# State-space scan by halves and segments, and experts' rows fetched by an indirect DMA, in a two-layer encoder kernel

## What was changed

1. The states are laid out in two halves of four channel tiles. VectorE starts on a half as soon as its inputs are there, steps through two segments of 16 chunks side by side (15 steps a half in place of 30 for all), and then adds the first segment's last state, times powers of the transition, to the second segment's 15 later chunks (8 operations of 480 elements a partition). GpSimd prepares these powers.
2. The y tiles of the first half follow that half's states. The table for GELU is loaded ahead, and VectorE makes the high copies of the last four y tiles.
3. The rows of experts 2 to 8 (and of the turn behind them) are fetched from a copy of x_tok in DRAM by an indirect DMA of GpSimd. After chunk 7 of each expert TensorE multiplies the one-hot matrix with the token numbers, ScalarE copies the indices out, and ahead of the last down projection 8 transposes stand in for the 32 matmuls. TensorE's loop over chunks becomes two loops.

```diff
@@ -39,11 +39,13 @@
 TURNS = 1 + NE + NOV
+MID = 8
 ALPHA = (2.0 * 2) ** 0.25
...
 POOL_W1 = 3
+SEG = 16
 L, NC, CG, PS = 8, 32, 16, 64
...
@@ -146,6 +149,8 @@
+        got = mem[:, R * ITEM + 2 * PER * ITEM + 2 * KT * P:][:, 0:D]
+        got_i = sbuf("got_i", [1], U32)
         y_hi = nc.alloc_sbuf_tensor_at("y_hi", [P, 2, D // 2], F32R, offset=xT_base + 24 * P)
@@ -238,16 +243,20 @@
         glu_l = [over_mem(f"glu_l{i}", i * ITEM, [ITEM]) for i in range(GLU_ITEMS)]
-        S = r(NC + 1, 2, 2, 2 * HT)
-        SR = U.rearrange("z a b -> z (a b)").rearrange("z (n r t) -> z n r t", n=NC, r=2)
-        glu_h = [over_mem(f"glu_h{x}", r.at + x * ITEM, [ITEM]) for x in range(2)]
-        pd = sg[:].rearrange("z a b -> z (a b)")[:, 0:16 * HT].rearrange("z (o i t) -> z o i t", o=2, i=2)
+        S = r(2, NC + 1, 2, 2, HT)
+        SR = U.rearrange("z a b -> z (a b)").rearrange("z (h n r t) -> z h n r t", h=2, n=NC, r=2)
+        glu_h = [over_mem("glu_h1", r.at, [ITEM])]
+        A8 = r(2, 2, SEG, 2, HT)
+        fix = r(SEG - 1, 2 * HT)
+        glu_h.insert(0, over_mem("glu_h0", r.at, [ITEM]))
+        pd = sg[:].rearrange("z a b -> z (a b)")[:, 0:16 * HT].rearrange("z (o s i t) -> z o s i t", o=2, s=2, i=2)
...
         q_d = dram("q_d", (KT, L * 2 * PR, 2, P))
+        xs_d = dram("xs_d", (SEQ, D))
         w1_d = dram("w1_d", (KT, P, 16 * P))
...
@@ -520,9 +530,27 @@
             pool.wait_ge(s["t_out"], 16 * L * KT)
+            pool.wait_ge(s["ffn_tile"], MT)
+            for x in range(2):
+                pstep(pool.tensor_copy(A8[:, :, x, 0], a8[:, :, x, 0]))
+            for lo in (1, 2, 4, 8):
+                n = min(lo, SEG - 1 - lo)
+                a_r, a_i = (A8[:, :, x, 0:n].rearrange("z h m d t -> z h m (d t)") for x in range(2))
+                m_r, m_i = (A8[:, :, x, lo - 1].rearrange("z h d t -> z h (d t)").unsqueeze(2)
+                            .to_broadcast([P, 2, n, 2 * HT]) for x in range(2))
+                o_r, o_i = (A8[:, :, x, lo:lo + n].rearrange("z h m d t -> z h m (d t)") for x in range(2))
+                f = fix.rearrange("z a b -> z (a b)")[:, 0:n * 4 * HT].rearrange("z (h m t) -> z h m t", h=2, m=n)
+                pstep(pool.tensor_tensor(o_r, a_r, m_r, ALU.mult))
+                pstep(pool.tensor_tensor(f, a_i, m_i, ALU.mult))
+                pstep(pool.tensor_tensor(o_r, o_r, f, ALU.subtract))
+                pstep(pool.tensor_tensor(o_i, a_r, m_i, ALU.mult))
+                pstep(pool.tensor_tensor(f, a_i, m_r, ALU.mult))
+                pstep(pool.tensor_tensor(o_i, o_i, f, ALU.add))
+            pool.sem_inc(s["a8_ok"], 1)
             ln_params(2)
...
+            pool.dma_start(xs_d.rearrange("(m p) d -> p m d", p=P), x_tok[:]).then_inc(s["xs_out"], 16)
             for m in range(MT):
@@ -554,7 +582,22 @@
             pstep(pool.tensor_scalar(posx[:, :, 1 + NE:TURNS], posx[:, :, 1 + NE:TURNS], -float(P), None, ALU.add))
-            pool.tensor_copy(over_i[:], nf[:, 0:2 + NOV]).then_inc(s["over_ok"], 1)
+            pstep(pool.tensor_copy(over_i[:], nf[:, 0:2 + NOV]))
+            pool.sem_inc(s["over_ok"], 1)
+
+            def fetch(turn):
+
+                pool.wait_ge(s["got_ok"], turn)
+                pool.indirect_dma_start(got, None, xs_d, bass.IndirectOffsetOnAxis(got_i[:], 0)
+                                        ).then_inc(s["got_in"], 16)
+
+            pool.wait_ge(s["xs_out"], 16)
+            for turn in range(1, 1 + NE):
+                fetch(turn)
+            n_over = pool.value_load(over_i[0:1, 0:1], min_val=0, max_val=NOV)
+            for i in range(NOV):
+                with pool.If(n_over > i):
+                    fetch(i + (1 + NE))
@@ -593,7 +636,7 @@
-        def swiglu_pe(pe, turn, after_first, before_last):
+        def swiglu_pe(pe, turn, after_first, at_mid, before_last):
             n = turn * NCH
@@ -601,10 +644,13 @@
             turn_h(pe, n + 1)
-            with pe.Fori(2, NCH) as c:
-                gate_up(pe, c + n)
-                down(pe, c + (n - 1), False, False)
-                turn_h(pe, c + n)
+            for lo, hi in ((2, MID), (MID, NCH)):
+                with pe.Fori(lo, hi) as c:
+                    gate_up(pe, c + n)
+                    down(pe, c + (n - 1), False, False)
+                    turn_h(pe, c + n)
+                if hi == MID:
+                    at_mid()
             before_last()
@@ -631,6 +677,10 @@
                         act.copy(hTh[:].rearrange("z t n -> z (t n)"), ps[:, 6, 0:FC]).then_inc(s["hT_hi"], 1)
+                        if c == MID - 1:
+                            act.wait_ge(s["idx_ps"], turn)
+                            act.wait_ge(s["got_in"], turn * 16 - 16)
+                            act.copy(got_i[:], ps[:, 3, 0:1]).then_inc(s["got_ok"], 1)
...
@@ -894,7 +944,7 @@
                                 g = slice(64 * g2, 64 * g2 + 64)
-                                mm = pe.matmul(y_at(k, p, g2), (SR[g, :, ri] if d else S[g, 0:NC, ri, 0])[:, :, k * PR + p],
+                                mm = pe.matmul(y_at(k, p, g2), (SR[g, k // 4, :, ri] if d else S[g, k // 4, 0:NC, ri, 0])[:, :, k % 4 * PR + p],
                                                w2v[g, ri, d, p, lo:lo + P], start=False, stop=d + ri == 2,
@@ -905,9 +955,10 @@
                 from_states(k)
-                if k:
+                if k % 4:
                     turn_y(pe, k - 1)
-            turn_y(pe, KT - 1)
+                if k % 4 == 3:
+                    turn_y(pe, k)
...
@@ -945,9 +996,9 @@
-            def gather(turn):
-
-                pe.wait_ge(s["hot_ok"], turn)
+            def gather_first():
+
+                pe.wait_ge(s["hot_ok"], 1)
                 for b, k0 in ((5, 0), (7, KT // 2)):
@@ -980,12 +1031,23 @@
                     mm.then_inc(s["scat_ps"], 1)
-                    gather(turn + 1)
-
-                swiglu_pe(pe, turn, lambda: scatter(turn), before_last)
+                    pe.wait_ge(s["got_in"], turn * 16)
+                    for b, k0 in ((5, 0), (7, KT // 2)):
+                        for k in range(k0, k0 + KT // 2):
+                            mm = pe.transpose(ps[:, b, (k - k0) * P:(k - k0 + 1) * P], got[:, k * P:(k + 1) * P], ident[:])
+                        mm.then_inc(s["gath_ps"], 1)
+
+                def at_mid():
+                    pe.wait_ge(s["acc_ok"], 4 * turn + 4)
+                    pe.wait_ge(s["hot_ok"], turn + 1)
+                    for m in range(MT):
+                        mm = pe.matmul(ps[:, 3, 0:1], pg[:, m, :], tok_i[:, m:m + 1], start=m == 0, stop=m == MT - 1)
+                    mm.then_inc(s["idx_ps"], 1)
+
+                swiglu_pe(pe, turn, lambda: scatter(turn), at_mid, before_last)
...
             pe.wait_ge(s["route_ok"], 1)
-            gather(1)
+            gather_first()
             with pe.Fori(1, 1 + NE) as turn:
@@ -1000,9 +1062,9 @@
-        def copy_y(act, k):
-            act.wait_ge(s["yt_ps"], k + 1)
-            act.copy(yh[:, k, :].rearrange("z (n i) -> z i n", i=L),
+        def copy_y(copy, eng, k):
+            eng.wait_ge(s["yt_ps"], k + 1)
+            copy(yh[:, k, :].rearrange("z (n i) -> z i n", i=L),
                      ps[:, YT[k % 4], 0:SEQ].rearrange("z (i n) -> z i n", i=L)).then_inc(s["yt_sb"], 1)
@@ -1126,14 +1188,18 @@
                     at = slice(1, NC + 1) if d == 0 else slice(NC, 0, -1)
-                    act.copy(S[:, at, :, d, k * PR:(k + 1) * PR], src).then_inc(s["s_sb"], 1)
+                    act.copy(S[:, k // 4, at, :, d, k % 4 * PR:(k % 4 + 1) * PR], src).then_inc(s["s_sb"], 1)
+            act.wait_ge(s["a8_ok"], 1)
             glu_high(act, 0)
+            act.preload_act_table(ACT.Gelu_apprx_tanh)
             act.wait_ge(s["t_used"], 1)
-            for half in range(2):
+
+            def turn_states(half):
                 act.wait_ge(s["fix_ok"], half + 1)
-                ts_ = slice(half * HT, (half + 1) * HT)
-                act.copy(SR[:, :, :, ts_], S[:, slice(NC - 1, None, -1), :, 1, ts_]).then_inc(s["sr_ok"], 1)
+                act.copy(SR[:, half], S[:, half, slice(NC - 1, None, -1), :, 1]).then_inc(s["sr_ok"], 1)
             for k in range(KT):
+                if k % 4 == 0:
+                    turn_states(k // 4)
                 act.wait_ge(s["y_ps"], k + 1)
@@ -1142,9 +1208,10 @@
                     act.activation(dst, src, ACT.Gelu_apprx_tanh).then_inc(s["y_g"], 1)
-                if k >= 1:
-                    copy_y(act, k - 1)
-            copy_y(act, KT - 1)
+                if 1 <= k < 4:
+                    copy_y(act.copy, act, k - 1)
+                if k == 3:
+                    copy_y(act.copy, act, 3)
             glu_high(act, 1)
...
@@ -1535,20 +1602,32 @@
             dve.wait_ge(s["w1_out"], 16 * KT)
-            step(dve.memset(S[:, 0], 0.0))
+            step(dve.memset(S[:, :, 0], 0.0))
             dve.wait_ge(s["u_ps"], 1)
...
                 copy_U(dve.tensor_copy, q).then_inc(s["u_sb"], 1)
```

(55 more changed lines are left out.)

## The computation

```python
def mixer_c(x, ...):                       # 64 groups of 16 channels, 64 complex states each
    for direction, reverse in ((0, False), (1, True)):
        ...
        bu = jnp.einsum('gpc,bsgc->bsgp', b_bar, uc)
        _, states = lax.associative_scan(_ssm_combine, (a, bu), reverse=reverse, axis=1)
        y = y + jnp.einsum('gcp,bsgp->bsgc', cmat, states).real
    y = jax.nn.gelu(y.reshape(Bsz, S, D_MODEL)).astype(x.dtype)
    return (y @ w_val) * jax.nn.sigmoid(y @ w_gate)

def moe_swiglu(x, router_w, w_gate, w_up, w_down):
    logits = jnp.dot(t, router_w)
    top_val, top_idx = lax.top_k(logits, TOP_K)
    ...
    for e in range(N_EXPERTS):
        out = out + combine[:, e:e + 1] * swiglu(t, w_gate[e], w_up[e], w_down[e])
```

## Baseline

| | before |
|---|---|
| median of 3 runs | 1411.13 us |
| the profiled execution's own time | 1409.12 us |
| its span | 1407.2 us |
| TensorE (PE) busy | 1241.5 us (88%) |
| VectorE (DVE) busy | 1108.5 us (79%) |
| ScalarE (ACT) busy | 757.1 us (54%) |
| GpSimd (POOL) busy | 109.6 us (8%) |
| granted TensorE clock, mean of the span | 0.925 |
| DMA, mean | 289 GB/s |

### One profiled run, no edit

How to read it: one execution, slowest core, us unless ns; L and a number is a source line. 1 busy time by engine, 2 the same in 40 slices (tenths; PEclk the granted TensorE clock), 3 DMA queues, 4 the chain that set the end, 5 groups by cost and what they waited for, 6 DMA issues and landing times.

```text
span 1407.2 us, 18719 instructions
## 1 busy us (share of the span) xinstructions
PE 1241.5 (88%) x6818; PEld 994.2 (71%) x6818; DVE 1108.5 (79%) x1138; ACT 757.1 (54%) x739; POOL 109.6 (8%) x125
## 2 busy tenths in 40 slices
PE   6938699989566596899999999999999999999994
PEld 3533577778455475788888888888888888888883
DVE  8375889987544537499799899898897997997996
ACT  1241333343111444377677677676776776776772
POOL 0313710000000001640000000000000000000000
PEclk9979899999765588799999999999999999999997
DMA  8445689998697454299799799799799797897960
GB/s 319 134 181 90 223 295 332 284 331 281 202 384 303 184 209 165 71 377 366 304 378 363 299 376 369 297 368 371 306 373 369 294 377 313 358 363 301 379 239 31
DMA packets 73501, 406.64 MB, mean 289 GB/s; under 512 B 8816, under 2 KB 23920, under 8 KB 27888
## 3 DMA queue, kind: packets, MB, share of 16 engines
q1 hardware_dynamic: 67824, 376.69, 69.2%
q0 software_dynamic: 5632, 29.37, 7.3%
HBM read 382.43 MB, written 23.59 MB: 289 GB/s over the span
## 4 chain that ended last, share of the span: by engine, by line
PE 68%; DVE 16%; issue 5%; DMA 5%; ACT 5%; SPq 1%; DVEq 0%; ACTq 0%
PE ps L564 19%; PE ps L566 19%; PE ps L565 19%; DVE mem L1210 6%; PE ps L706 3%; DVE ffn_wl L1439 2%; DMA mem<-in_ffn_w 2%; ACT wh L615 2%; PE ps L861 2%; PE ps L583 1%; DVE res L1217 1%; DMA mem<-in_s_bt 1%; PE ps L768 1%; DVE sg L1210 1%; DMA mem<-in_w_in 1%
## 5 line engine op out<-in xcount | busy, mean ns | idle before, releaser
L637 DVE TENSOR_TENSOR wl<-mem,wh 128x2048 fp32r<-128x2048 f32 x266 | 609.4, 2294 | 73.4 <-ACT wh L615 72.4
L615 ACT CAST wh<-mem 128x2048 fp32r<-128x2048 f32 x266 | 507.7, 1912 | 127.4 <-PE ps L566 127.3
L564 PE MATMUL ps<-wh,xl 128*128 128x512 f32 x704 | 281.4, 400 | 2.9 <-DVE xl L1446 1.6
L566 PE MATMUL ps<-wh,xh 128*128 128x512 f32 x704 | 274.9, 390 | 0.0
L565 PE MATMUL ps<-wl,xh 128*128 128x512 f32 x704 | 274.2, 390 | 0.0
L564 PEld LDWEIGHTS ps<-wh,xl 128*128 128x128 f32 x704 | 132.1, 188 | 29.8 <-issue 4.7
L566 PEld LDWEIGHTS ps<-wh,xh 128*128 128x128 f32 x704 | 132.1, 188 | 28.6
L565 PEld LDWEIGHTS ps<-wl,xh 128*128 128x128 f32 x704 | 132.4, 188 | 25.3
L564 PE MATMUL ps<-wh,hTl 128*128 128x512 f32 x352 | 137.9, 392 | 2.0 <-DVE hTl L652 2.0
L566 PE MATMUL ps<-wh,hTh 128*128 128x512 f32 x352 | 137.3, 390 | 0.0
L565 PE MATMUL ps<-wl,hTh 128*128 128x512 f32 x352 | 137.0, 389 | 0.0
(11 more groups left out here) (237 smaller groups left out, 1524.3 us busy)
## 6 DMA issues: line engine op xcount, KB each, us to landing
mem<-in_moe_w SPq DMA_DIRECT2D x266, 1024.0 KB, 6.7
mem<-in_ffn_w SPq DMA_DIRECT2D x33, 1024.0 KB, 8.8
w_d<-mem SPq DMA_DIRECT2D x8, 1152.0 KB, 8.4
mem<-w_d SPq DMA_DIRECT2D x8, 1152.0 KB, 6.2
mem<-q_d POOLq DMA_DIRECT2D x8, 1024.0 KB, 17.5
mem<-in_s_bt POOLq DMA_DIRECT2D x8, 1024.0 KB, 10.9
w_d<-mem POOLq DMA_DIRECT2D x8, 1024.0 KB, 9.7
mem<-w_d SPq DMA_DIRECT2D x8, 1024.0 KB, 8.3
```

Of the source, the lines that this page charges most:

```text
L564: pe.matmul(o, ll, rh, start=start, stop=False)
L566: return pe.matmul(o, lh, rh, start=False, stop=stop)
L615: act.copy(wh[:, j, :], ring[:, slot, :]).then_inc(s["gu_hi" if j < 2 else "dn_hi"], 1)
L637: dve.tensor_tensor(wl[:, j, :], ring[:, slot, :], wh[:, j, :].bitcast(F32), ALU.subtract).then_inc(s["gu_lo" if j < 2 else "dn_lo"], 1)
```

## Forecast, written ahead of the run

It took a serial chain from the inputs through VectorE's scan to the last y tile as the bound. From 1411 us, 14 saved behind the scan and 5 added in the experts gave 1402 us, range 1393 to 1417.

## Measured

Change in run time: -0.39%.

| | before | after |
|---|---|---|
| median of 8 runs | 1410.54 us (1408.43 to 1415.54) | 1405.12 us (1401.14 to 1408.69) |
| span of the profiled execution | 1407.2 us | 1402.3 us |
| first weight matmul of the first expert | 583.91 us | 566.41 us |
| last y_lo of the last expert begins | 1386.08 us | 1381.11 us |
| VectorE (DVE) busy | 1108.5 us | 1124.7 us |

The ratio of after to before is 0.9961, with a 95% interval of 0.9943 to 0.9979: some 5.5 us faster. The table already shows that this is a difference of two larger terms. The experts begin 17.5 us earlier, and take 814.7 us in place of 802.2 us up to their last y_lo, 12.5 us more.

A forecast was written before the change was run, and what follows sets the result against it.

The forecast's parts named there:

- The scan itself: VectorE's scan by halves: ends near 448.5 and 471 us, eight corrections 5.6 us a half, VectorE finishing only 2 us earlier.
- The gain behind the scan: Between scan and GLU: work going ahead leaves about 13.5 us, GLU starts near 486 rather than 500.7, saving 14 us.
- The gather's removal: TensorE at each expert's end: gives back nothing, since the down projection needs hTl and TensorE will wait where it gathered.
- The index matmuls and the second loop: New TensorE work in the experts: 0.5 to 0.8 us an expert, 4 to 6 us in all.
- The clock: Idle TensorE at expert ends falls to 1.2 GHz, about 3 us for each of eight, giving 1426 us; slower: 0.13.

## Afterwards

### Why the prediction was right about the direction and wrong about two sizes

The main cause of the measured outcome, 5.4 us less, is a gain and a loss that nearly cancel: the new scan, mainly by running the first half's y tiles under the second half's scan, brought the experts' start 17.5 us forward, and the new gather lengthened the eight experts by 12.5 us, most of it because TensorE, left waiting where it had gathered, ran the matmuls behind the wait at the lower clock. With the new scan and the old gather the kernel took 1394.4 us; with the old scan and the new gather 1425.3 us; with both 1405.1 us; with neither 1410.5 us.

- **The scan itself.** The prediction said that segments and halves would bring VectorE's end forward by 2 us only, from 473 to 471 us, since the steps handle as many elements as before and eight corrections of 0.7 us are added to each half. That is what the trace shows: 447.0 us for the first half, 470.7 for the second, 0.67 us a correction. Two small misses cancel in it: VectorE began 1.2 us earlier than forecast, and the second half, beside the y tiles, took 23.5 us where 22.4 were forecast (22.2 with the y tiles held back).
- **The gain behind the scan.** The mechanism was right and the term too small: 14 us were forecast, and the GLU began 18.2 us earlier (482.5 and not 500.7). With both halves' states held to the end of the scan the kernel took 1420.3 us and the GLU began 13.9 us later, which shows that the overlap carries most of the gain; at most 4.3 us are left for all the rest. Two things were missed. The first is a slip in the sum: its own terms, a scan that ends at 471 us and 13.5 us behind it, give 484.5 us, 16.2 us earlier than before, and not the 486 us and 14 us that it went on with; the 2 us of the earlier scan fell out. The second is the pace of the last y tiles, which left 11.8 us behind the scan and not 13.5. They followed each other at 2.95 us before, with the granted clock at 0.50 from 472 to 500 us, and at 1.86 us after, with the clock at 1.00 from 476 to 480 us. The copies moved to VectorE are not what sped them up: with the states held, the copies stay on VectorE and the clock at 0.50, and the last tiles come 3.0 us apart again. Why the clock rises within one burst of y tiles and not within another stays open.
- **The gather's removal.** The prediction said that it gives nothing back, because the matmuls filled a wait for hTl. So it is: TensorE now waits 3.0 us at each expert's end, 24.0 us in all against 2.0 us, and the down projection starts at the same distance.
- **The index matmuls and the second loop.** 4 to 6 us were forecast. With TensorE kept busy in the wait, the experts took 804.9 us against 802.2 us before: 2.7 us, which the fetch's traffic shares. The index matmuls take 0.60 us of TensorE in an expert, and the first expert reaches its end 0.32 us later than before (93.25 us from its first weight matmul to the small group ahead of the transposes, against 92.93). The fetch landed after 10.4 us (median), and TensorE never waited for it.
- **The clock: the step that failed.** The fall to 1.2 GHz in the emptied wait stood in the prediction only as the way to a slower kernel, at about 3 us for each of eight experts, and the sum left it out. It happened at six of eight ends and cost about 1.6 us at each, since some eight matmuls ran at the lower level before the granted clock was back at 1.00. In all that is 9.3 us by VectorE's idle time ahead of y_lo, or 9.8 us by the run that filled the wait with unused products. The Trainium skill (TensorE: Matmul & The Clock Gate, Part 1, "Wait — 56ns, not 53.3ns?") gives 426.7 and 215.7 ns from start to start for 512 columns at the two levels; the trace agrees at the lower one with 0.43 us, and shows 0.23 us at the higher.

The forecast of 1402 us lay 3 us below the measured 1405.1 because the two errors had opposite signs: about 3.5 us too little gain and 7.5 us too little loss. So near a total is partly luck.

### What to carry to other kernels

Before work of the busiest engine is taken out, look at what the next instruction waits for: if another engine's result ends last, the work was filling a wait, and taking it out leaves idle time, which on TensorE can also lower its clock for the matmuls behind it. In a chain of stages, look at what letting the first half of the next stage run under a stage is worth, and not only at making the stage shorter: here the first gave 13.9 us and all the rest at most 4.3. And two parts of a change that act in different stages should be timed apart: here one alone is worth about 16 us and the other costs 13 to 15.

### What the runs showed of the hardware

TensorE waited equally long, 3.0 us, at all eight ends, and the clock fell at six of them: the same gap does not always have the same price. The two kernels that kept the new gather without a filled wait, one with the old scan and one with the y tiles held back, show six of eight again. The fall does not always lie in the gap: at the fifth end the matmuls first followed one another at 0.23 us, and at 0.43 us only from 1.6 us after they had begun again. In these gaps the engine had run only the 8 transposes and the few small matmuls ahead of them. With the wait filled by unused products the clock stayed at 1.00 at all eight.

GpSimd's preparation of the transition powers lay beside a layer norm on VectorE that is on the chain. The timeline of the kernel after, where VectorE's operation took 1.28 us in the kernel before:

```profile
397.54 1.57 DVE L1284 SCALAR_TENSOR_TENSOR res<-res,mv,lnp 128x1024 f32<-128x1024 f32 x1 [0.16 <-DVE ln_s L1281]
...
400.51 1.83 DVE L1284 SCALAR_TENSOR_TENSOR x_tok<-res,ln_s,lnp 128x1024 f32<-128x1024 f32 x1
```

The whole norm took 15.7 us in place of 14.2 us. GpSimd's own operations were stretched too, where they lay beside these: 1.59 us for one of 256 elements that took 0.72 us otherwise. The Trainium skill (GPSIMD Engine Reference, 8. Key points) says that GpSimd shares its SBUF interfaces with VectorE and contends with instructions that have two SBUF inputs; the trace agrees with these numbers.
